# Router products and token turns moved between the out projection's tiles, the norm's root applied per token, two expert quads split during the gather, and Silu in place of Sigmoid

## Chip, core and metric

The kernel runs on one NeuronCore of one Trainium2 chip. The core has a matrix engine (TensorE, PE in the rows; its weight loads are PEld), a vector engine (VectorE, DVE), a scalar engine (ScalarE, ACT), GpSimd (POOL) and a sync engine (SP) that issues most of the DMAs. The metric is the device time of one execution in microseconds. Times inside an execution are counted from the start of the profiled span.

## The reference

Two transformer blocks are computed one after the other on 512 tokens of width 1024. Only the end of the second block is touched by the change: the out projection, the second norm, the router and the experts.

```python
x = x + merged @ w_out[i]                       # the out projection
h = rms_norm_2(x, ffn_norm_gain[i])             # x * rsqrt(mean(x*x) + EPS) * gain
x = x + hierarchical_moe(h, ...)
...
group_logits = ht @ w_group_router + group_bias       # 4 groups, the best one is taken
expert_logits = ht @ w_expert_router + expert_bias    # 16 experts, 2 of the group's 4 are taken
...
a = jnp.einsum('td,edf->tef', ht, w_e_gate)
u = jnp.einsum('td,edf->tef', ht, w_e_up)
hid = jax.nn.silu(a) * u * gates[:, :, None]
out = hid.reshape(t, N_EXPERTS * D_EXPERT) @ w_e_down.reshape(N_EXPERTS * D_EXPERT, d)
```

The root of a token is one number per token. So it can be multiplied in before the matrix products (as the kernel before does) or after them.

## The kernel before

Every f32 product is made of three matmuls: each operand is split into a high part (written by ScalarE as a rounded copy) and a low part (the rest, subtracted by VectorE), and `three` (lines 638 to 640) multiplies low by high, high by high and high by low. Weights come as tiles of 128 by 1024 through a ring; `split_high` (L604, ScalarE) and `split_low` (L631, VectorE) split the tile that comes next while TensorE works on the current one. TensorE writes to four PSUM banks `DP` in turn and waits, before it writes a bank again, until that bank was read. All orders are written out by hand for each engine, and semaphores join them.

The stages that matter here, in order:

1. **Out projection.** Eight tiles of 24 matmuls of 512 columns. After each tile VectorE adds the bank to `X` (L3156), ScalarE squares the sum (L818), and VectorE adds up the squares over the tiles (`norm_add`, L833).
2. **Norm.** After the last tile TensorE sums the squares over the partitions (L840), ScalarE makes the root (Ln and Exp, L848, L851), and for each of the eight feature tiles VectorE multiplies `X` by gain and root (L867), ScalarE copies the high part `HH` (L878), VectorE subtracts for the low part `HL` (L856).
3. **Router.** Three matmuls for each feature tile as it becomes ready (20 outputs wide), a copy of the logits (L2316), four small transposes (L1615). Then a chain of small VectorE steps (`route`, L3206 to L3238) chooses a group for each token and its slot among 7 cells of 128 slots; in it TensorE counts the groups (L1631, L1632). It ends with `SEL` (L3240, L3241), the 0/1 matrix that gathers tokens.
4. **Token turns.** 64 transposes (L1623) of `HH` and `HL`, which stand by features, into `HTOK`, by tokens. TensorE makes them while VectorE runs the route.
5. **Gather.** 128 matmuls (L1644) multiply `HTOK` by `SEL` into `G`; ScalarE copies each bank out (L2339). In the second half of the gather ScalarE splits the four weight tiles of the first quad (L2330), one for each k. Then follow a diagonal product (L1649) and 28 small ones that carry the gates to the slots (L1653).
6. **Experts.** 42 quads in the order of `QUADS`: in each of 7 cells four that make gate and up values of one expert each (kinds 0 to 3, 24 matmuls, `G` times four split tiles) and two for the way down (kinds 4, 5). Two buffers `MW0` and `MW1` hold the split weights of even and odd quads, so the split for quad i+1 may start when quad i-1 is done. In program order ScalarE does, for each i: leave quad i-1 (a Sigmoid of the gate half, L2354, or a copy of the result, L2357), then four high parts for quad i+1. VectorE does: leave quad i-1 (two products that make `HID`, L3284 and L3289, or a subtraction), then four low parts (L3276). After the first quad of a cell TensorE turns the hidden values of the cell before (`turn`, L1679), and ScalarE and VectorE split them (`HT`, L2364 and L3303).
7. **Scatter.** POOL has built the matrix `SELT` (L1108), and 112 matmuls (L1698) bring the results back to the tokens.

The raw expert tiles are brought by SP into `MRAW`, a ring of eight, as soon as the route knows the groups.

Of the kernel before, what the change touches and what calls it, by code (L numbers as in the profile page):

```python
# [42 lines left out]
ROUTE_STEPS = (9, 13, 22, 36, 55)  # L43
# [177 lines left out]
def backbone_kernel(nc, a, out_d):  # L221
# [12 lines left out]
    with ctx:  # L234
# [25 lines left out]
        with ExitStack() as s9:  # L260
            G = sb(s9, "G", [P, 2, CELLS, KT, P], FR)
            HTOK = sb(s9, "HTOK", [P, 2, LAT // P, D], FR)
            HT = sb(s9, "HT", [P, 2, KT, P], FR)

        with ExitStack() as s10:
            GPLACE = sb(s10, "GPLACE", [P, 2, CELLS, KT, P])
            MW1 = sb(s10, "MW1", [P, 2, 4, TILE], FR)
# [29 lines left out]
        def s6_small():  # L297

            return (3 * KT * 20 + 14 * 16 + 64 + 8 + 8 + P + 16 + 16 + 24 + 32 + 8 + 8 + 8 + 32 + 32)
# [65 lines left out]
        with ExitStack() as s6:  # L365
# [15 lines left out]
            GATE8 = sb(s6, "GATE8", [P, 4, 2, 4], FR)  # L381
            GSLOT = sb(s6, "GSLOT", [P, CELLS, 4])
            SEL = sb(s6, "SEL", [P, 4, CELLS * P], FR)
            MW0 = sb(s6, "MW0", [P, 2, 4, TILE], FR)
# [10 lines left out]
        def SIGMOID(i):  # L395

            return TQF[:, D + 256 * (i % 2):D + 256 * (i % 2) + 256]
# [5 lines left out]
        def WEIGHTS2(u):  # L403

            return TQ[:, u % 2, 0:2 * P].rearrange("p (e n) -> p e n", n=P)

# [127 lines left out]
        LOGITS = SQ[0:20, 0, :]  # L534
# [45 lines left out]
        ROUTE_LOGITS, ROUTE_GROUP, ROUTE_CELLS, ROUTE_EXPERT, ROUTE_GATES = ROUTE_STEPS  # L580
        TOKEN_GROUPS = 16
# [447 lines left out]
        def _(sp):  # L1029
# [23 lines left out]
            for i, (c, kind) in enumerate(QUADS):  # L1053
                for t in range(4):
                    j = 4 * i + t
                    if j == RING:
                        sp.wait_ge(mm_done, DENSE_GROUPS)
# [53 lines left out]
        def _(pe):  # L1111
# [486 lines left out]

            for t in range(KT):
# [4 lines left out]
            norm_sum_added(pe, "ffn", LAT)  # L1604


            pe.wait_ge(sem("router_split"), 2)
            for k in range(KT):
                norm_ready("ffn", LAT)(pe, k)
                last = three(pe, XP[0:20, 0, :], RWH[:, k * 20:(k + 1) * 20], RWL[:, k * 20:(k + 1) * 20],  # L1610
                             HH[:, k, 0:LAT], HL[:, k, 0:LAT], k == 0, k == KT - 1)
            last.then_inc(sem("router_made"), 1)
            pe.wait_ge(sem("router_split"), 3)
            for m in range(4):
                last = pe.transpose(XP[:, 0, m * 20:(m + 1) * 20], LOGITS[:, m * P:(m + 1) * P], IDENT[0:20, 0:20])  # L1615
            last.then_inc(sem("router_made"), 1)

            def token_turn(h, m, half):

                group_begin(pe, at)  # L1620
                for i in range(4):
                    x = (HH, HL)[h][:, 4 * half + i, m * P:(m + 1) * P].bitcast(F32)
                    last = pe.transpose(DP[:, bank(at), i * P:(i + 1) * P], x, IDENT)  # L1623
                last.then_inc(mm_done, 1)
                at.n += 1

            assert at.n == DENSE_GROUPS
            for i in range(TOKEN_GROUPS):
                if i == 4:
                    pe.wait_ge(sem("route"), ROUTE_GROUP)  # L1630
                    pe.matmul(XP[:, 1, 0:16], TRI[:, :], RT[:, 3, 0:16], start=True, stop=True)  # L1631
                    pe.matmul(XP[:, 1, 16:32], ONES, RT[:, 3, 0:16], start=True, stop=True).then_inc(sem("router_made"), 1)  # L1632
                token_turn(i // 8, i // 2 % 4, i % 2)

# [4 lines left out]
            for k in range(KT):  # L1639
                for h in range(2):  # L1640
                    for a0, b0 in ((0, LAT), (LAT, CELLS * P)):
                        group_begin(pe, at)
                        for m in range(4):
                            last = pe.matmul(DP[:, bank(at), 0:b0 - a0], HTOK[:, h, m, k * P:(k + 1) * P], SEL[:, m, a0:b0],  # L1644
# [3 lines left out]
            pe.wait_ge(sem("tokens_selected"), 12)  # L1648
            pe.matmul(XP[:, 2, :].rearrange("p (m n) -> p m n", n=P), ONES, DIAG, start=True, stop=True).then_inc(sem("router_made"), 1)  # L1649
# [1771 lines left out]
```

## Time and profile before

| | |
|---|---|
| median of 3 runs | 2665.66 us (2662.23 to 2670.85) |
| profiled execution | 2661.2 us |
| its span | 2659.2 us, so 2.0 us lie around the span |
| mean granted TensorE clock | 0.969 |
| busy: PE, DVE, ACT | 92%, 64%, 41% of the span |

The profile is of one execution. A busy share is an average over stages with different limits, so the rows further down are read stage by stage. The two levels of the TensorE clock are 1.2 and 2.4 GHz, which the profile writes as 0.50 and 1.00.

### The profile page before, as it was taken

To read this page: it belongs to the slowest core of one execution; us is meant where nothing else is said; L and a number is where in the kernel's file an instruction comes from. 1 tells how busy PE (TensorE), PEld (TensorE's weight loads), DVE (VectorE), ACT (ScalarE), POOL (GpSimd) and SP (SyncE) were. 2 spreads that over 40 slices of the span, in tenths; PEclk is the share of its full clock that TensorE was granted. 3 is DMA by queue.
4 is the path that set the end of the run, shared out by engine and by line. 5 is a ranking of instruction groups with operands and counts; after the bars stand their busy time and mean duration, and the time that the engine had idled before them with its cause. 6 is when DMAs were issued, how large, how long until landed. Compare 5 with 4: busy or idle time off the path is not lost. (4 is left out here: it accounts for less than half of the span.)

```text
span 2659.2 us, 32740 instructions
## 1 busy us (share of the span) xinstructions
PE 2456.0 (92%) x12252; PEld 2029.1 (76%) x12252; DVE 1689.5 (64%) x2738; ACT 1088.2 (41%) x1739; POOL 94.3 (4%) x111
## 2 busy tenths in 40 slices
PE   6969899899999998899998899998889999899998
PEld 5865558699999997687776788887766667677776
DVE  7667778775646466655553634446347997569994
ACT  4424443431212133423333422334446663377773
POOL 0000000000000000000000000000001330020000
PEclk8989999899999999999999999998999999999999
DMA  7220004133323332011111222222211222159993
GB/s 254 89 85 1 0 1 166 49 127 127 127 96 127 103 127 87 17 48 48 42 39 48 71 96 100 99 96 79 76 64 44 72 68 71 41 200 343 342 338 137
DMA packets 78131, 275.62 MB, mean 104 GB/s; under 512 B 8800, under 2 KB 9312, under 8 KB 77856
## 3 DMA queue, kind: packets, MB, share of 16 engines
q1 hardware_dynamic: 74016, 265.74, 28.6%
q10 hardware_dynamic: 3968, 7.88, 1.0%
q8 instruction: 97, 1.59, 0.3%
q14 instruction: 50, 0.41, 0.1%
HBM read 271.49 MB, written 2.10 MB: 103 GB/s over the span
## 5 line engine op out<-in xcount | busy, mean ns | idle before, releaser
L638 PE MATMUL DP<-HH,WL 128*128 128x384 f32 (+2 forms) x1408 | 517.7, 368 | 28.9 <-DVE WL L631 21.8
L640 PE MATMUL DP<-HL,WH 128*128 128x384 f32 (+2 forms) x1408 | 504.3, 358 | 0.0
L639 PE MATMUL DP<-HH,WH 128*128 128x384 f32 (+2 forms) x1408 | 504.3, 358 | 0.0
L631 DVE TENSOR_TENSOR WL<-RAW,WH 128x1024 fp32r<-128x1024 f32 x230 | 280.9, 1224 | 217.4 <-ACT WH L604 210.8
L638 PE MATMUL DP<-A,WL 128*128 128x384 f32 (+2 forms) x1072 | 382.0, 356 | 22.6 <-issue 8.3
L639 PE MATMUL DP<-A,WH 128*128 128x384 f32 (+2 forms) x1072 | 378.9, 353 | 0.0
L640 PE MATMUL DP<-A,WH 128*128 128x384 f32 (+2 forms) x1072 | 378.6, 353 | 0.0
L604 ACT ACTIVATE WH<-RAW 128x1024 fp32r<-128x1024 f32 x230 | 241.2, 1051 | 291.5 <-PE DP L640 211.8
L638 PEld LDWEIGHTS DP<-HH,WL 128*128 128x128 f32 x1408 | 267.5, 190 | 67.8 <-DVE WL L631 32.6
L639 PEld LDWEIGHTS DP<-HH,WH 128*128 128x128 f32 x1408 | 267.4, 190 | 29.4 <-issue 5.5
L640 PEld LDWEIGHTS DP<-HL,WH 128*128 128x128 f32 x1408 | 267.1, 190 | 25.5
L638 PEld LDWEIGHTS DP<-A,WL 128*128 128x128 f32 x1072 | 204.1, 190 | 43.1 <-issue 14.7
L768 DVE SCALAR_TENSOR_TENSOR MPROD<-RAW,COND 128x1024 f32<-128x1024 f32 x180 | 220.1, 1223 | 13.2 <-DMA RAW<-in_stream 6.1
L639 PEld LDWEIGHTS DP<-A,WH 128*128 128x128 f32 x1072 | 204.4, 191 | 16.5 <-issue 0.5
L640 PEld LDWEIGHTS DP<-A,WH 128*128 128x128 f32 x1072 | 204.0, 190 | 16.5
L3276 DVE TENSOR_TENSOR MW<-MRAW,MW 128x1024 fp32r<-128x1024 f32 x168 | 196.4, 1230 | 17.9 <-ACT MW L2330 17.7
L2330 ACT ACTIVATE MW<-MRAW 128x1024 fp32r<-128x1024 f32 x168 | 163.9, 1052 | 0.0
L638 PE MATMUL DP<-WH,HL 128*128 128x256 f32 x304 | 93.0, 306 | 18.3 <-issue 17.3
L2611 DVE TENSOR_TENSOR Y<-DP,Y 128x384 f32<-128x384 f32 (+2 forms) x64 | 35.2, 555 | 111.9 <-PE DP L640 111.9
L1898 ACT ACTIVATE SQ<-TQ 128x384 f32<-128x384 f32 (+2 forms) x64 | 33.6, 525 | 163.2 <-DVE TQ L2632 163.2
L638 PE MATMUL DP<-MW,G 128*128 128x512 f32 x224 | 89.7, 400 | 9.3 <-DVE MW L3276 9.2
L1827 ACT ACTIVATE PT<-XP 128x512 f32<-128x512 f32 x88 | 50.9, 593 | 98.8 <-PE XP L1205 54.6
(416 smaller groups left out, 3885.1 us busy)
## 6 DMA issues: line engine op xcount, KB each, us to landing
RAW<-in_stream SPq DMA_DIRECT2D x326, 512.0 KB, 3.3
MRAW<-in_stream SPq DMA_DIRECT2D x168, 512.0 KB, 5.4
MATS<-in_ssm ACTq DMA_DIRECT2D x16, 256.0 KB, 2.6
X<-in_x SPq DMA_DIRECT2D x8, 384.0 KB, 9.9
BW<-in_rel ACTq DMA_DIRECT2D x4, 512.0 KB, 3.4
out<-X SPq DMA_DIRECT2D x8, 256.0 KB, 2.0
COND<-in_cond SPq DMA_DIRECT2D x1, 1024.0 KB, 4.9
CONST<-in_const SPq DMA_DIRECT2D x1, 256.0 KB, 4.9
```

Of the source, the lines that this page charges most:

```text
L604: act.activation(WH[:, nxt.d % WRING, :], RAW[:, nxt.u % RING, :], ACT.Copy).then_inc(hi_done, 1)
L631: dve.tensor_tensor(WL[:, w, :], RAW[:, nxt.u % RING, :], WH[:, w, :].bitcast(F32), ALU.subtract).then_inc(raw_done[nxt.u % RING], 1)
L638: pe.matmul(out, al, bh, start=first, stop=False)
L639: pe.matmul(out, ah, bh, start=False, stop=False)
L640: return pe.matmul(out, ah, bl, start=False, stop=last)
L768: dve.scalar_tensor_tensor(MPROD[:, :], RAW[:, at.u % RING, :], 1.0, COND[:, s, :], ALU.mult, ALU.mult, accum_out=MODT[:, col, s:s + 1]).t ...
L1827: act.activation(PT[:, s % PT_RING, :], XP[:, s % 2, :], ACT.Exp).then_inc(sem("exponentials"), 1)
L1898: act.activation(SQ[:, i % 2, 0:b0 - a0], r, ACT.Square)
L2330: act.activation(MW(i, 0)[:, t, :], MRAW[:, j % ERING, :], ACT.Copy).then_inc(hi_done, 1)
L2611: dve.tensor_tensor(y, DP[:, bank(at), 0:b0 - a0], y, ALU.add).then_inc(bank_free[bank(at)], 1)
L3276: dve.tensor_tensor(MW(i, 1)[:, t, :], MRAW[:, j % ERING, :], MW(i, 0)[:, t, :].bitcast(F32), ALU.subtract).then_inc(sem("expert_taken"), 1)
```

## The change

The gain alone, without the root, is applied to `X` during the out projection, into `AH` and `AL`; the router product and the turn of feature tile t-1 follow tile t of the out projection on TensorE. The root is made per token as a column of four numbers (`GATES5`), multiplies the logits, and travels through the slot products as a fifth column: it becomes the scale of the gate's activation and a factor of the slot's weight. `HTOK` lies in `MW1`, by k, and the gather takes k in the order 0, 4, 1, 5, 2, 6, 3, 7, so that `MW1` becomes free piece by piece and the tiles of quad 1 can be split during the gather as well as those of quad 0. The products for the slots come after quad 0. Silu takes the place of Sigmoid and of one VectorE product. Cut to its core:

```diff
+            def router_product(k):
+                norm_wait(pe, "ffn", "low", k + 1)
+                last = three(pe, XP[0:20, 0, :], RWH[...], RWL[...], AH[:, k, 0:LAT], AL[:, k, 0:LAT], k == 0, k == KT - 1)
+            def token_turns(k):
+                for h in range(2):
+                    group_begin(pe, at)
+                    for m in range(4):
+                        last = pe.transpose(DP[:, bank(at), m * P:(m + 1) * P], (AH, AL)[h][:, k, m * P:(m + 1) * P].bitcast(F32), IDENT)
             for t in range(KT):
                 ...
                     feature_tile(pe, at, HH, HL, c512)
+                if t >= 1:
+                    if t == 1:
+                        pe.wait_ge(sem("router_split"), 2)
+                    router_product(t - 1)
+                    token_turns(t - 1)
-            norm_sum_added(pe, "ffn", LAT)
-            pe.wait_ge(sem("router_split"), 2)
-            for k in range(KT):
-                last = three(pe, XP[0:20, 0, :], ..., HH[:, k, 0:LAT], HL[:, k, 0:LAT], k == 0, k == KT - 1)
+            router_product(KT - 1)
+            norm_wait(pe, "ffn", "added", KT - 1)
+            for m in range(4):
+                last = pe.matmul(XP[:, 2, m:m + 1], TR[:, m * P:(m + 1) * P], ONES[:, 0:1], start=True, stop=True)
...
 ScalarE
             for t in range(KT):
                 split_high(act, at, nxt)
                 wait_read(act, at, 0)
+                act.activation(AH[:, t, 0:LAT], X[:, t, 0:LAT], ACT.Copy, scale=vec("ffn_gain", t))
                 norm_square(act, "ffn", Xk(LAT), LAT, t)
+                if 1 <= t < KT - 1:
+                    token_copied(t - 1)
...
-                if k >= 4:
-                    expert_high(0, k - 4)
+                expert_high(o // 4, o % 4)
...
-                    act.activation(SIGMOID(n), DP[:, i % BANKS, 0:256], ACT.Sigmoid)
+                    if n == 0:
+                        act.wait_ge(sem("route"), ROUTE_SLOTS)
+                    act.activation(SILU(n), DP[:, i % BANKS, 0:256], ACT.Silu, scale=GSLOT[:, c, 4:5])
...
 VectorE
                 add_to_x(t)
+                dve.scalar_tensor_tensor(AL[:, t, 0:LAT], X[:, t, 0:LAT], vec("ffn_gain", t), AH[:, t, 0:LAT].bitcast(F32),
+                                         ALU.mult, ALU.subtract)
+                if t == 1:
+                    dve.tensor_tensor(RWL[:, :], RW[:, :], RWH[:, :].bitcast(F32), ALU.subtract)
-            norm_scale(dve, "ffn", Xk(LAT), LAT, lambda k, s: vec("ffn_gain", k), nil)
...
-                    dve.scalar_tensor_tensor(SIGMOID(n), DP[:, i % BANKS, 0:256], GSLOT[:, c, kind:kind + 1], SIGMOID(n), ALU.mult, ALU.mult)
-                    dve.tensor_tensor(HID[...], DP[:, i % BANKS, 256:512], SIGMOID(n), ALU.mult)
+                    dve.scalar_tensor_tensor(HID[...], DP[:, i % BANKS, 256:512], WEIGHT[:, c, kind:kind + 1], SILU(n), ALU.mult, ALU.mult)
```

In what follows a row gives the line, the operation, what it writes and reads, and the shape. On TensorE, from the end of the router's products to the gather, the order before was this (XP<-HH,RWL and its two followers are the router's product of one feature tile, L1615 the transposes of the logits, L1623 the token turns, L1631 and L1632 the counts, L1644 the gather):

```order
L638 MATMUL XP<-HH,RWL 20x512
L639 MATMUL XP<-HH,RWH 20x512
L640 MATMUL XP<-HL,RWH 20x512
L1615 MATMUL XP<-CONST,SQ 128x20 x4
L1623 MATMUL DP<-CONST,HH 128x128 x16
L1631 MATMUL XP<-RT,TRI 128x16
L1632 MATMUL XP<-RT,CONST 128x16
L1623 MATMUL DP<-CONST,HH 128x128 x16
L1623 MATMUL DP<-CONST,HL 128x128 x32
L1644 MATMUL DP<-SEL,HTOK 128x512 x4
```

Of the changed kernel, from the last matmul of the out projection's last tile (lines 643 to 645 are now those of `three`, L1617 the token turns, L1636 the sums of squares per token, L1640 the transposes of the logits, L1655 the gather):

```order
L645 MATMUL DP<-HL,WH 128x512
L643 MATMUL XP<-A,RWL 20x512
L644 MATMUL XP<-A,RWH 20x512
L645 MATMUL XP<-A,RWH 20x512
L1617 MATMUL DP<-CONST,A 128x128 x8
L643 MATMUL XP<-A,RWL 20x512
L644 MATMUL XP<-A,RWH 20x512
L645 MATMUL XP<-A,RWH 20x512
L1636 MATMUL XP<-CONST,TR 128x1 x4
L1640 MATMUL XP<-CONST,X 128x20 x4
L1617 MATMUL DP<-CONST,A 128x128 x8
L1644 MATMUL XP<-RT,TRI 128x16
```

Eight turns are left ahead of the counts and none behind them; the first four rows behind the tile, three products and eight turns, now stand behind each of the tiles 1 to 7.

On TensorE at the end of the gather, before (L1649 is the diagonal product, L1653 the slot products, DP<-MW,G quad 0):

```order
L1644 MATMUL DP<-SEL,HTOK 128x512 x4
L1644 MATMUL DP<-SEL,HTOK 128x384 x4
L1649 MATMUL XP<-TQ,CONST 128x512
L1653 MATMUL XP<-GATE,SEL 128x8 x28
L638 MATMUL DP<-MW,G 128x512
```

The same products in the changed kernel, between the last three matmuls of quad 0 and the first three of quad 1:

```order
L643 MATMUL DP<-MW,G 128x512
L644 MATMUL DP<-MW,G 128x512
L645 MATMUL DP<-MW,G 128x512
L1665 MATMUL XP<-TQ,CONST 128x512
L1669 MATMUL XP<-GATE10,SEL 128x10 x28
L643 MATMUL DP<-MW,G 128x512
L644 MATMUL DP<-MW,G 128x512
L645 MATMUL DP<-MW,G 128x512
```

The diagonal product and the 28 slot products have moved behind quad 0.

On ScalarE at the end of the gather, before (G<-DP copies a bank out, MW<-MRAW makes high parts, L2345 copies the diagonal product, L2354 is the Sigmoid of a gate half):

```order
L2339 ACTIVATE G<-DP 128x3x128
L2330 ACTIVATE MW<-MRAW 128x1024
L2345 ACTIVATE TR<-XP 128x512
L2330 ACTIVATE MW<-MRAW 128x1024 x4
L2354 ACT_TABLE_LOAD
L2354 ACTIVATE TQ<-DP 128x256
L2330 ACTIVATE MW<-MRAW 128x1024 x4
L2354 ACTIVATE TQ<-DP 128x256
```

And in the changed kernel (L2382 is the Silu of a gate half):

```order
L2366 ACTIVATE G<-DP 128x3x128
L2356 ACTIVATE MW<-MRAW 128x1024
L2371 ACTIVATE TR<-XP 128x512
L2382 ACTIVATE TQ<-DP,GSLOT 128x256
L2356 ACTIVATE MW<-MRAW 128x1024 x4
L2382 ACTIVATE TQ<-DP,GSLOT 128x256
L2356 ACTIVATE MW<-MRAW 128x1024 x4
L2382 ACTIVATE TQ<-DP,GSLOT 128x256
```

The four high parts of quad 1 are gone from here (they stand in the gather), and the first Silu, which reads GSLOT, is now ahead of the high parts of quad 2, as the first Sigmoid was. The table load has moved into the gather, ahead of the copies of the fourth k.

Before, one high part stood behind each k of the gather's second half; now one stands behind each of the eight. Both kernels load 44 tables in all, none of them behind the first gate quad's activation.

## Rows read from the trace of the kernel before

**Rows 1.** Busy time by stretch: length, PE, PEld, DVE, ACT, POOL, granted clock, DMA.
```profile
2277.90:2310.30 32.40, 32.40 (x144) 26.66 (x143) 13.28 (x16) 8.77 (x12) 0.00 (x0) 1.00 0.10 32
2310.30:2317.70 7.40, 1.34 (x3) 0.30 (x2) 5.33 (x13) 3.33 (x5) 0.00 (x0) 0.86 0.00 1
2317.70:2322.40 4.70, 4.64 (x10) 1.01 (x11) 4.59 (x7) 2.17 (x3) 0.00 (x0) 0.50 0.00 0
2368.50:2630.00 261.50, 242.49 (x1066) 193.15 (x1065) 232.56 (x249) 181.66 (x220) 19.18 (x7) 1.00 0.87 316
```
**Rows 2.** Timeline of DVE, norm and route: start, length, then idle before and its releaser.
```profile
2310.56 0.69 DVE L3156 TENSOR_TENSOR X<-DP,X 128x512 f32<-128x512 f32 x1 [4.15 <-PE DP L640]
...
2312.56 0.32 DVE L3168 TENSOR_TENSOR RWL<-RW,RWH 128x160 fp32r<-128x160 f32 x1
...
2316.86 0.75 DVE L856 SCALAR_TENSOR_TENSOR HL<-TQ,NIL,HH 128x512 fp32r<-128x512 f32 x1
...
2329.40 0.23 DVE L3208 TENSOR_TENSOR EL<-XP,ROWS 128x64 f32<-128x64 f32 x1
```
**Rows 3.** Timeline of PE from the token turns to quad 2.
```profile
2329.14 1.97 PE L1623 MATMUL DP<-CONST,HH 128*128 128x128 f32 x16
2331.13 0.40 PE L1631 MATMUL XP<-RT,TRI 128*128 128x16 f32 x2
2331.37 0.38 PE L1632 MATMUL XP<-RT,CONST 128*128 128x16 f32 x2
...
2338.60 26.18 PE L1644 MATMUL DP<-SEL,HTOK 128*128 128x512 f32 x128 [1.54 <-DVE TQ L3244]
2364.62 1.02 PE L1649 MATMUL XP<-TQ,CONST 128*128 128x512 f32 x2
...
2368.52 0.48 PE L638 MATMUL DP<-MW,G 128*128 128x512 f32 x1
...
2380.75 0.50 PE L638 MATMUL DP<-MW,G 128*128 128x512 f32 x1 [0.54 <-DVE MW L3276]
```
**Rows 4.** Timeline of ACT: a table load elsewhere, copies with and without pointer, the gather.
```profile
2020.16 1.28 ACT L2230 ACT_TABLE_LOAD   x1
...
2021.46 0.87 ACT L2180 ACTIVATE PTS<-XP 128x384 f32<-128x384 f32 x2
...
2267.90 0.63 ACT L2300 ACTIVATE HH<-TQ 128x512 fp32r<-128x512 f32 x1 [3.86 <-DVE TQ L3150]
...
2318.43 0.72 ACT L878 ACTIVATE HH<-TQ,NIL 128x512 fp32r<-128x512 f32 x1 [0.94 <-DVE TQ L867]
...
2357.64 1.19 ACT L2339 ACTIVATE G<-DP 128x512 fp32r<-128x512 f32 x2 [0.24 <-PE DP L1644]
```
**Rows 5.** Timeline of POOL and DVE at the start of the experts.
```profile
2368.84 19.18 POOL L1108 TENSOR_SCALAR SELT<-TR,SLOT 128x512 fp32r<-128x512 f32 x7 [170.50 <-PE XP L1653]
...
2381.61 5.04 DVE L3276 TENSOR_TENSOR MW<-MRAW,MW 128x1024 fp32r<-128x1024 f32 x4
```
**Rows 6.** Timeline of all engines around one leaving of a gate quad, in the last cell.
```profile
2571.09 0.39 ACT L2354 ACTIVATE TQ<-DP 128x256 f32<-128x256 f32 x1 [2.26 <-PE DP L640]
...
2571.37 3.90 ACT L2330 ACTIVATE MW<-MRAW 128x1024 fp32r<-128x1024 f32 x4
2571.51 0.48 DVE L3284 SCALAR_TENSOR_TENSOR TQ<-DP,GSLOT,TQ 128x256 f32<-128x256 f32 x1 [0.86 <-ACT TQ L2354]
...
2572.02 0.42 DVE L3289 TENSOR_TENSOR TQ<-DP,TQ 128x256 f32<-128x256 f32 x1
...
2572.46 4.63 DVE L3276 TENSOR_TENSOR MW<-MRAW,MW 128x1024 fp32r<-128x1024 f32 x4
...
2577.14 0.50 PE L638 MATMUL DP<-MW,G 128*128 128x512 f32 x1 [0.61 <-DVE MW L3276]
```
**Rows 7.** The same, behind the turned halves of the cell: ACT, then DVE.
```profile
2584.34 3.90 ACT L2330 ACTIVATE MW<-MRAW 128x1024 fp32r<-128x1024 f32 x4
...
2585.43 4.63 DVE L3276 TENSOR_TENSOR MW<-MRAW,MW 128x1024 fp32r<-128x1024 f32 x4
```

More of the change, by code:

```diff
@@ L42 @@
 ERING = 8
-ROUTE_STEPS = (9, 13, 22, 36, 55)
+ROUTE_STEPS = (10, 14, 23, 37, 56, 58)
 VEC = {}
@@ L1603, in _ @@
                     feature_tile(pe, at, HH, HL, c512)
-            norm_sum_added(pe, "ffn", LAT)
-            pe.wait_ge(sem("router_split"), 2)
-            for k in range(KT):
[L1609 to L1612, printed above, removed]
+                if t == KT - 1:
+                    assert at.n == DENSE_GROUPS + TURNED_BESIDE
@@ L1614, in _ @@
             for m in range(4):
-                last = pe.transpose(XP[:, 0, m * 20:(m + 1) * 20], LOGITS[:, m * P:(m + 1) * P], IDENT[0:20, 0:20])
+                last = pe.transpose(XP[:, 0, m * 20:(m + 1) * 20], LOGITS[:, m // 2, m % 2 * P:m % 2 * P + P], IDENT[0:20, 0:20])
             last.then_inc(sem("router_made"), 1)
[L1618 to L1633, printed above, removed]
+            token_turns(KT - 1)
+            pe.wait_ge(sem("route"), ROUTE_GROUP)
@@ L1636, in _ @@
+            pe.matmul(XP[:, 1, 0:16], TRI[:, :], RT[:, 3, 0:16], start=True, stop=True)
+            pe.matmul(XP[:, 1, 16:32], ONES, RT[:, 3, 0:16], start=True, stop=True).then_inc(sem("router_made"), 1)
             for b in range(BANKS):
@@ L1638, in _ @@
             pe.wait_ge(sem("tokens_selected"), 8)
-            for k in range(KT):
+            for k in GATHER_ORDER:
                 for h in range(2):
@@ L1643, in _ @@
                         for m in range(4):
-                            last = pe.matmul(DP[:, bank(at), 0:b0 - a0], HTOK[:, h, m, k * P:(k + 1) * P], SEL[:, m, a0:b0],
+                            last = pe.matmul(DP[:, bank(at), 0:b0 - a0], HTOK(k, h)[:, m * P:(m + 1) * P], SEL[:, m, a0:b0],
                                              start=(m == 0), stop=(m == 3))
@@ L2330, in expert_high @@
                 act.activation(MW(i, 0)[:, t, :], MRAW[:, j % ERING, :], ACT.Copy).then_inc(hi_done, 1)
-            for k in range(KT):
-                if k == 2:
+            for o, k in enumerate(GATHER_ORDER):
+                if o == 3:
                     act.wait_ge(sem("route"), ROUTE_EXPERT)
                     act.activation(RT[:, 6, 0:16], RT[:, 6, 0:16], ACT.Exp).then_inc(sem("route_exp"), 1)
+                    act.preload_act_table(ACT.Silu)
                 for h in range(2):
@@ L2353, in quad_left @@
                         act.wait_ge(sem("hidden_made"), n - 1)
-                    act.activation(SIGMOID(n), DP[:, i % BANKS, 0:256], ACT.Sigmoid).then_inc(sem("expert_sigmoid"), 1)
+                    if n == 0:
+                        act.wait_ge(sem("route"), ROUTE_SLOTS)
+                    act.activation(SILU(n), DP[:, i % BANKS, 0:256], ACT.Silu, scale=GSLOT[:, c, 4:5]).then_inc(sem("expert_silu"), 1)
                 else:
```

148 lines of the change are left out of this document (86 added, 62 removed).

## The prediction

> **What bounds the kernel now.** I read the stages around the change first (busy time by stretch), then the timelines of the engines that end the waits in them. The rest of the kernel, up to the out projection's first tile, issues the same work in the same order and is left alone.
>
> In the out projection TensorE is the bound: 144 matmuls of 512 columns fill 32.40 of 32.40 us at the full clock, 0.225 us each and 5.4 us a tile [rows 1]. So whatever is put between its tiles lengthens it. Behind it the bound is a chain: the last addition starts at 2310.56 [rows 2], the gather at 2338.60 [rows 3], 28.04 us later. In it TensorE had 1.34 us of work in 7.40 us and then ran 4.70 us at clock 0.50 [rows 1]. The turns cost nothing there, since VectorE's route runs meanwhile (2329.40 to 2338.60, [rows 2, 3]). The gather is TensorE's: 26.18 us without a gap [rows 3], with ScalarE 0.24 us idle in a pair of copies even where it also splits a tile [rows 4]. In the expert loop TensorE is busy 242.49 of 261.50 us and VectorE 232.56 [rows 1]: neither is full, because they hand over to each other. One round shows it: the Sigmoid at 2571.09, the high parts from 2571.37, the low parts from 2572.46 (4.63 us), the quad at 2577.14 after 0.61 us of waiting [rows 6].
>
> **The change part by part.**
>
> *Between the tiles.* Three router matmuls of 512 columns, 3 x 0.225 = 0.68 us, and eight turns at (2331.13 - 2329.14)/16 = 0.124, 0.99 us [rows 1, 3]: 1.67 us behind each of the tiles 1 to 7. Six of these lie ahead of the last tile's end: 10.0 us. (The seventh runs while the last tile is added and split.) The first has a wait too: the low part of the router's weights is queued on VectorE behind the addition and the low part of tile 1, so TensorE waits for addition 0.69, gain copy 0.72, low part 0.75, weights' low part 0.32 and their handovers, 2.7 us in all [rows 2, 4] (0.72, not 0.63, because the gain is a pointer). Tile 2 stands behind that wait. ScalarE's and VectorE's added work in a round, about 1.9 us (gain copy 0.72, two copies of turns 1.19) and 0.75, fits beside a round of now 7.1 us, and the split tile is ready early. Together the last tile ends 12.7 us later.
>
> *From the last tile to the gather.* Removed: eight rounds of scaling and splitting, and the wait for the root ahead of them. Now: addition 0.69, gain copy 0.72, low part 0.75, last router product 0.68, together 2.84 us; four sums per token at 0.24 (the distance of two like pairs, 2331.13 and 2331.37 [rows 3]), 0.96; Ln and Exp of four columns, for which the nearest small row is 0.23 each [rows 2]; handovers, an estimated 0.4; the logits' product with the root, 0.26. That is 4.95 us to the step that started at 2329.40, and the route from there is unchanged, 9.20 us. Sum 14.2 for 28.0: 13.8 us saved. With the 12.7 above the gather starts 1.1 us earlier. This is the heart of it: the turns were hidden behind the route, and are now paid between the tiles.
>
> *What the gather meets.* With the turns gone TensorE has nothing from the counts (done at 2331.75 in the old numbering) to the gather at 2338.60, 6.9 us [rows 3]. Before, a stretch of 7.40 us with 1.34 us of work was followed by 4.70 us at half clock [rows 1]. So I let the gather start cold: half of 4.70 is lost, a little less for its 384-column matmuls, 2.2 us (bounds 0 and 2.7). On this a rule is weighed. The Trainium skill, TensorE: Matmul & The Clock Gate, section What's actually happening, says that the count of cold matmuls varies from run to run and is not to be fitted; by it this term would be dropped, and the sum be 2.2 less. The row is of this kernel, so it stays.
>
> *ScalarE in the gather.* Eight high parts instead of four: the 0.24 us of slack says that they fit. The table load, off the path before, now stands in it: 1.28 us, and the next operation starts 1.30 after its start [rows 4]. With Exp ScalarE falls 1.5 us behind; a bank is wanted again three groups after it is written, 3 x 26.18/32 = 2.45 us, of which a copy behind a high part uses about 1.3 (an estimate from these rows). So 1.1 is covered and 0.4 us is lost (bounds 0 and 1.5). The Trainium skill, ScalarE: Activation LUTs, section What ACT_TABLE_LOAD costs, speaks against this place: about 2.66 us for each switch, a drain included. By it TensorE would lose some 1.8 us here; no drain shows behind the load in these rows, so 0.4 stands.
>
> *Quads 0 to 4.* Before: gather's end 2364.62, slot products to 2368.52 (3.90), quad 2 at 2380.75, 16.13 us behind the gather [rows 3]. Now quad 0 waits for the last copies (1.19 for two, the last one about 0.75 behind the matmul [rows 4]), runs 5.45 (24 x 0.225, the first a little longer), then the slot products 3.90. Quad 1 follows at once, its tiles split: that is the gain meant. But ScalarE leaves quad 0 with a Silu that waits for the slot weights, and quad 2's high parts are queued behind that Silu. From the end of the slot products: two small VectorE steps and handovers 0.7, Silu to the first high part 0.37, that part 1.05, four low parts 5.04 (not 4.63, while POOL runs its 19.18 us [rows 5]), handovers 0.1: 7.25. So quad 2 starts 0.75 + 5.45 + 3.90 + 7.25 = 17.35 us behind the gather, 1.2 later than before; TensorE waits there 1.8 us instead of 0.54. With one more low set under POOL, 1.3 us at quad 4 (bounds -1.3, if the slots were there in time, and 2).
>
> *Silu.* 28 products of VectorE go, 2572.02 - 2571.51 = 0.51 us each [rows 6], 14.3 us of busy time. What of it reaches the end? At 2572.46 the low parts start when the product has ended (2572.44), but also when the first high part has (2571.37 + 1.05 = 2572.42) [rows 6]: with the product gone ScalarE holds them at the same time. Behind the turned halves the first high part ends at 2584.34 + 1.05 = 2585.39, and VectorE starts at 2585.43 [rows 7]: 0.04 to gain. Behind a way-down quad there is no Sigmoid. So I count nothing in the loop (bounds 0 and 14.3), but the last gate quad, whose hidden values TensorE turns at once, ends its leaving about 0.35 earlier. Against it: Silu reads its scale by a pointer, 0.72 - 0.63 = 0.09 us [rows 4], in one chain of each cell from 1 to 6, 0.5. No row shows a Silu; Sigmoid's 0.39 with the pointer's 0.09 is the nearest. Net 0.15.
>
> Sum: -1.1 + 2.2 + 0.4 + 1.3 + 0.15 = +2.95, about +3 us. Against the profiled execution, 2661.2, that is 2664.2. This execution lies 4.5 below the median of the runs, 2665.66, to which the same change gives **2668.6 us**, 0.1% slower. A measurement of this kernel can tell about 0.3%, 8 us, from no change; so the forecast is no change.
>
> **The rivals.**
> 1. *VectorE's relief comes through.* If the low parts in the loop wait for VectorE rather than for the high part, the 28 x 0.51 = 14.3 us come off: 2668.6 - 14.3 + 0.35 = 2654.7. For it: VectorE is busy 89% of the loop, and the 0.61 us wait names it. Against it: the two ends 0.02 and 0.04 us apart [rows 6, 7]. It decides from half of them, 0.3 us a leaving.
> 2. *Slower: the clock falls in the out projection.* The wait of 2.7 us behind tile 1 and the many short turns let TensorE drop to 0.50 there. The stretch is some 43 us of work, so at worst 43 us: 2711. It decides once 16 us of it run at half clock; one drop like that of 4.70 us is only 2.4. Against it: turns and counts in the old order follow each other without a gap at 0.124 us, and the stall is less than half of the one that went before the old drop.
> 3. *The forecast's losses stay away.* Clock kept ahead of the gather and slot weights in time for the quad 2 split: 2.2 and 2.6 less, 2663.8. For it: nothing; a run with one of the two is 2666.
> 4. *Nothing gets faster, ScalarE falls behind.* If each k of the gather took ScalarE 0.5 us more than TensorE, 4 us: 2672.6.
>
> **How the numbers follow.** Forecast 0.70, rival 1 0.06, rival 2 0.05, rival 3 0.13, rival 4 0.06. The likeliest case gives 2668.6. Its bounds, with the runs' own spread of 4.3 us to either side, reach from 2660 (cold start and quad terms at their low ends) to 2677 (table, quads, clock and Silu at their high ends, rival 4 in it). Rival 3 lies inside; rivals 1 and 2 and part of the spread stay out, under 2 in 10. Faster by over 0.3%: rival 1, 0.06. Slower by over 0.3%: rival 2 and the top of the forecast's spread, 0.10. The rest, 0.84, is no change.
>
> **What would show it.** Right: a wait of 2.5 to 3 us behind tile 1; tiles 7.1 us apart; the gather 14 us behind the last addition and its first 4 to 5 us at clock 0.50; a first Silu held until after the slot products; quad 2 about 17 us behind the gather; cells of the experts' loop as long as before, low parts starting when the first high part ends. Wrong: cells shorter by a microsecond or more (rival 1), clock below 1.00 between the tiles (rival 2), or a gather without gap and cold start (rival 3). A Silu far from 0.48 us, or a table load among the quads, would break the sum altogether.

## The result, and the profile after

The changed kernel takes 2671.59 us in the median (2667.49 to 2677.17, 14 runs), the kernel before 2664.9 us beside it (2660.72 to 2673.01, 14 runs). The ratio of after to before is 1.0024, with a 95% interval of 1.0015 to 1.0032: some 6.7 us slower, below what was taken as the bound of a change (0.3%). Forecast were 2668.6 us and no change.

The profiled execution of after has a span of 2671.6 us, 12.4 us more than the one of before. Of these, 5.2 us lie ahead of the first addition of the out projection (2277.12 for 2271.96), where the two programs do the same. In the 14 profiles of this study that addition stands anywhere between 2271.5 and 2288.0, and one kernel profiled twice (turns_spread) has it at 2279.17 and 2274.22. So from here on I count from the first addition to the end of the span: 387.24 us before, 394.48 after, and 386.84 and 394.28 in a second profile of each. The change costs 7.2 to 7.4 us there, which fits the 6.7 of the medians.

Busy time by stretch of the changed kernel, columns as in [rows 1]:

```profile
2287.50:2290.15 2.65, 2.65 (x9) 2.13 (x7) 0.68 (x1) 1.68 (x3) 0.00 (x0) 0.52 0.00 0
2290.15:2329.40 39.25, 39.25 (x195) 31.44 (x194) 16.63 (x29) 14.85 (x24) 0.00 (x0) 1.00 0.04 14
2336.30:2344.25 7.95, 1.04 (x5) 0.96 (x5) 6.19 (x27) 0.36 (x1) 0.00 (x0) 0.50 0.00 0
2344.25:2348.80 4.55, 4.55 (x13) 3.94 (x14) 3.42 (x20) 1.09 (x2) 0.00 (x0) 0.58 0.90 294
2379.40:2383.43 4.03, 4.03 (x31) 3.79 (x29) 0.00 (x0) 0.60 (x1) 0.00 (x0) 0.85 0.01 4
2383.43:2389.10 5.67, 5.67 (x15) 4.44 (x16) 4.40 (x6) 4.25 (x5) 5.36 (x3) 0.50 0.12 35
```

The clock is at or near 0.50 in three places where TensorE has much to do: behind the wait at tile 1 (0.52), at the gather's start (0.58) and, falling in the slot products (0.85), in quad 1 (0.50). Only the second was in the forecast. In the third row, which holds the counts ahead of the gather, the clock is at 0.50 too, but TensorE has only 1.04 us of work there. Between the later tiles TensorE is busy without a gap at full clock (39.25 of 39.25 us). The wait itself and what follows, on TensorE (start, length, then the idle time before and its releaser):

```profile
2285.59 0.41 PE L643 MATMUL XP<-A,RWL 128*20 128x512 f32 x1 [2.56 <-DVE RWL L3206]
2286.29 1.56 PE L1617 MATMUL DP<-CONST,A 128*128 128x128 f32 x8
2294.92 1.03 PE L1617 MATMUL DP<-CONST,A 128*128 128x128 f32 x8
2336.33 0.61 PE L1644 MATMUL XP<-RT,TRI 128*128 128x16 f32 x2 [1.09 <-DVE RT L3234]
2344.25 14.04 PE L1655 MATMUL DP<-SEL,MW 128*128 128x512 f32 x59 [6.88 <-DVE TQ L3278]
2373.36 0.50 PE L643 MATMUL DP<-MW,G 128*128 128x512 f32 x1 [0.58 <-ACT G L2366]
2379.40 4.17 PE L1669 MATMUL XP<-GATE,SEL 128*128 128x10 f32 x28
2398.43 0.49 PE L643 MATMUL DP<-MW,G 128*128 128x512 f32 x1 [1.12 <-DVE MW L3310]
2409.61 1.03 PE L1693 MATMUL XP<-CONST,TQ 128*128 128x128 f32 x8
2641.98 26.37 PE L1714 MATMUL DP<-SELT,G 128*128 128x512 f32 x112 [1.50 <-DVE G L3327]
```

VectorE gives the ends of the tiles (L3184 adds a tile) and the start of the route (LOGIT, the logits' product with the root):

```profile
2283.07 0.69 DVE L3184 TENSOR_TENSOR X<-DP,X 128x512 f32<-128x512 f32 x1
2285.22 0.32 DVE L3206 TENSOR_TENSOR RWL<-RW,RWH 128x160 fp32r<-128x160 f32 x1
2294.44 0.69 DVE L3184 TENSOR_TENSOR X<-DP,X 128x512 f32<-128x512 f32 x1 [3.74 <-PE DP L645]
2301.48 0.69 DVE L3184 TENSOR_TENSOR X<-DP,X 128x512 f32<-128x512 f32 x1 [1.89 <-PE DP L645]
...
2329.58 0.69 DVE L3184 TENSOR_TENSOR X<-DP,X 128x512 f32<-128x512 f32 x1 [4.80 <-PE DP L645]
2334.18 0.24 DVE L3240 TENSOR_TENSOR LOGIT<-XP,GATES 128x80 f32<-128x80 f32 x1 [1.76 <-ACT GATES L2343]
...
2383.61 0.23 DVE L3340 TENSOR_REDUCE GSLOT<-XP 128x35 f32<-128x70 f32 x1 [8.09 <-PE XP L1669]
2383.87 0.59 DVE L3341 TENSOR_TENSOR WEIGHT<-GSLOT 128x28 f32<-128x28 f32 x1
...
2386.01 5.05 DVE L3310 TENSOR_TENSOR MW<-MRAW,MW 128x1024 fp32r<-128x1024 f32 x4 [0.39 <-ACT MW L2356]
```

On ScalarE the table load in the gather and the first Silu:

```profile
2357.57 1.28 ACT L2362 ACT_TABLE_LOAD   x1
2358.86 1.85 ACT L2366 ACTIVATE G<-DP 128x512 fp32r<-128x512 f32 x4
...
2384.56 0.47 ACT L2382 ACTIVATE TQ<-DP,GSLOT 128x256 f32<-128x256 f32 x1 [3.96 <-DVE WEIGHT L3341]
```

Stage by stage, in all kernels profiled (us; "add" is L3156, L3184 after, "turn" the first turn of hidden values; ratio to the kernel before, with its interval; "again" is a second profile of the same kernel):

| kernel | first to last add | to gather | to first turn | to scatter | to end | sum | ratio |
|---|---|---|---|---|---|---|---|
| before | 38.60 | 28.04 | 59.55 | 232.21 | 28.84 | 387.24 | |
| before_again | 38.55 | 28.05 | 59.55 | 231.85 | 28.84 | 386.84 | |
| after | 52.46 | 14.67 | 65.36 | 232.37 | 29.62 | 394.48 | 1.0024 (1.0015 to 1.0032) |
| after_again | 52.45 | 14.63 | 65.32 | 232.30 | 29.58 | 394.28 | |
| weights_early | 48.06 | 14.19 | 64.74 | 232.32 | 29.56 | 388.87 | 1.0011 (0.9999 to 1.0023) |
| slots_first | 52.48 | 14.64 | 62.03 | 232.35 | 29.57 | 391.07 | 1.0018 (1.0005 to 1.0032) |
| turns_back | 47.10 | 16.23 | 63.66 | 232.29 | 29.53 | 388.81 | 1.0003 (0.9991 to 1.0014) |
| silu_alone | 38.57 | 28.08 | 59.53 | 231.80 | 29.59 | 387.57 | 1.0010 (0.9999 to 1.0021) |
| filled_gap | 52.46 | 14.62 | 62.42 | 232.47 | 29.59 | 391.56 | 1.0011 (1.0000 to 1.0022) |
| aligned | 52.42 | 14.63 | 65.26 | 232.21 | 29.45 | 393.97 | 1.0025 (1.0015 to 1.0035) |
| moved_back | 42.70 | 15.86 | 60.35 | 232.25 | 29.44 | 380.60 | 0.9975 (0.9959 to 0.9991) |
| moved_back_again | 42.75 | 15.86 | 60.36 | 232.37 | 29.53 | 380.87 | |
| turns_spread | 42.74 | 14.38 | 61.94 | 231.96 | 28.81 | 379.83 | 0.9978 (0.9965 to 0.9992) |
| turns_spread_again | 42.75 | 14.21 | 61.90 | 232.23 | 28.89 | 379.98 | |

The ratios hold the jitter ahead of the first addition too, and tell steps of 2 us apart badly; the stages of the profiles, which repeat within 0.4 us in the sum and in each stage for the four kernels profiled twice, are what the verdicts below rest on. The other kernels have one profile each.

### The profile page after: what moved, and what is told of

It reads as the page before. It is cut to its first block and busy times, and to the rows that moved or that the text cites. A ratio compares the mean times of both kernels' runs of the same rounds, so it can differ in the third digit from the quotient of the medians.

```text
span 2671.6 us, 32714 instructions
## 1 busy us (share of the span) xinstructions
PE 2467.6 (92%) x12258; PEld 2038.5 (76%) x12258; DVE 1673.6 (63%) x2704; ACT 1087.6 (41%) x1739; POOL 91.0 (3%) x111
```

## The experiments

**after_again**, the changed kernel a second time.

> The changed kernel once more, unaltered, for a second profile. The first had four stretches at clock 0.50 behind the change's own places: 2.7 us behind the wait of 2.56 us at tile 1, the counts, 4.5 us at the gather's start, and 5.5 us from the last slot products into quad 1. If they belong to the program (theory A), all four are here again within 1 us, the gather starts 67 us and the first turn of hidden values 132.5 us behind the first addition. If they were chance (theory B), one or two of them are missing, and each that is missing shortens its stage by 1.5 to 2.5 us. The first addition stood at 2277.12, 5.2 us later than in the kernel before, though the program ahead of it is the same: if that is only where transfers land, it moves by some microseconds here too; if it belongs to the changed program, it is again within 1 us of 2277.

52.45, 14.63, 65.32 us, the sum 394.28, and the same three stretches at half clock: tile 2 ended 11.38 us behind tile 1, the gather's first 4.8 us ran at 0.61, quad 1's first 6 us at 0.51. Theory A holds: all of it came again in a second execution. The first addition stood at 2276.12, which left open whether its place belongs to the changed program; the runs below, from 2271.5 to 2288.0, say no.

**weights_early.**

```diff
             for t in range(KT):
+                if t == 1:
+                    dve.wait_ge(sem("router_split"), 1)
+                    dve.tensor_tensor(RWL[:, :], RW[:, :], RWH[:, :].bitcast(F32), ALU.subtract)
                 split_low(dve, nxt)
                 ...
-                if t == 1:
-                    dve.wait_ge(sem("router_split"), 1)
-                    dve.tensor_tensor(RWL[:, :], RW[:, :], RWH[:, :].bitcast(F32), ALU.subtract)
```

> The low part of the router's weights is made ahead of tile 1's addition instead of behind its low part; nothing else changes. Theory A (the wait behind tile 1 costs itself and the drop of the clock behind it): the wait of 2.56 us goes, the eight turns behind it take 0.8 us instead of 1.2 and the six matmuls after them 0.225 us instead of 0.43; first to last addition 4.2 us shorter than in the changed kernel (52.46 us there, so 48.3), time about 2667. Theory B (the drop comes from the many short turns, not from the wait): the clock falls at the first turns all the same, 2.6 us are won, time about 2669. Theory C (the wait is taken over by the copies of the turns, which hold the next split back): nothing is won, 2671.6.

Time 2668.01 us. On TensorE behind tile 1 no wait stands any more, and the eight turns take 1.04 us instead of 1.56:

```profile
2293.74 0.40 PE L643 MATMUL XP<-A,RWL 128*20 128x512 f32 x1
...
2294.43 1.04 PE L1617 MATMUL DP<-CONST,A 128*128 128x128 f32 x8
```

First to last addition is 4.40 us shorter: the wait (2.56), the half clock behind it (eight turns and six matmuls, 1.6), and 0.2 that isn't accounted for. Theory A: the turns stayed and the drop of the clock went with the wait. Another 1.1 us came in the two stages behind, where quad 1's first 6 us ran at 0.76 instead of 0.51; that wasn't aimed at.

**slots_first.**

```diff
+            slot_weights()
             for b in range(BANKS):
                 wait_read(pe, at, b + 1)
 ...
                 quad(i, c, kind)
-                if i == 0:
-                    slot_weights()
```

> The diagonal and slot products stand ahead of quad 0 again, as in the kernel before; quads 0 and 1 are still both split in the gather. Theory A (their place behind quad 0 costs the time between gather and first turn: the first Silu and behind it the high parts of quad 2 wait for the slot weights, and quad 1 starts at half clock): quad 2 starts some 16.7 us behind the gather's last matmul instead of 19.1, the first turn of hidden values 3.5 us earlier against the gather than in the changed kernel (65.36 us behind its start there, so 61.9), time about 2668. Theory B (quad 1's slow start was the cost, and the narrow slot products let the clock fall wherever they stand): quad 0 starts at half clock instead, about 1 us is won. Theory C (ScalarE and POOL set the pace of the first quads anyway): no more than 0.5 us.

Time 2669.72 us; gather to first turn 62.03 us, 3.33 less than after. Theory A in its size. TensorE's slot products, the first Silu, and what VectorE does behind it; then the slot products and quad 0 as stretches:

```profile
2370.81 3.59 PE L1666 MATMUL XP<-GATE,SEL 128*128 128x10 f32 x28
...
2380.03 0.47 ACT L2381 ACTIVATE TQ<-DP,GSLOT 128x256 f32<-128x256 f32 x1 [7.55 <-PE DP L645]
...
2380.60 0.48 DVE L3319 SCALAR_TENSOR_TENSOR TQ<-DP,WEIGHT,TQ 128x256 f32<-128x256 f32 x1 [5.31 <-ACT TQ L2381]
2381.48 5.04 DVE L3309 TENSOR_TENSOR MW<-MRAW,MW 128x1024 fp32r<-128x1024 f32 x4 [0.40 <-ACT MW L2355]
```

```profile
2370.30:2374.20 3.90, 3.90 (x32) 3.42 (x30) 1.23 (x1) 2.08 (x4) 0.00 (x0) 1.00 0.39 143
2374.20:2379.70 5.50, 5.50 (x26) 4.56 (x26) 0.83 (x2) 0.00 (x0) 5.13 (x4) 1.00 0.29 98
```

The Silu now follows quad 0 at once. But look at the 5.31 us for which VectorE has nothing: quad 2 uses quad 0's buffer, so its split can't start ahead of quad 0's end, however early quad 1 was split. From quad 0's start to the first turn it takes 2404.08 - 2374.26 = 29.82 us, and 29.63 in the kernel before (2398.15 - 2368.52), which splits only quad 0 ahead. The second quad split in the gather gained nothing here.

**turns_back.**

```diff
-        TURNED_BESIDE = 2 * (KT - 2)
+        TURNED_BESIDE = 0
                     router_product(t - 1)
-                    token_turns(t - 1)
 ...
-            token_turns(KT - 1)
+            for k in range(2):
+                token_turns(k)
             pe.wait_ge(sem("route"), ROUTE_GROUP)
             ...
+            for k in range(2, KT):
+                token_turns(k)
```

> All 64 token turns and their 16 copies stand behind the router again, beside VectorE's route, as in the kernel before; the router's products stay between the tiles of the out projection. Theory A (turns cost TensorE 0.99 us a tile between the tiles and nothing beside the route, and keep the clock up ahead of the gather): additions of tiles 2 to 7 stand 6.1 us apart instead of 7.03, last addition to gather stays at 14.7 us, the gather starts at clock 1.00 without the 2.4 us of its cold start; 5.8 + 2.4 = 8.2 us won, time about 2663.4. Theory B (the copies, 16 of about 0.6 us, can't start until the route's first exponential, and the gather waits for them): last addition to gather grows by 1 to 2 us, 6.5 us won, 2665. Theory C (the clock is not helped by the turns): cold start as in the changed kernel, 5.8 us won, 2666.

Time 2664.94 us. Tiles 6.13 us apart, first to last addition 5.36 us shorter, and the gather starts at clock 1.00; but it stands 16.23 us behind the last addition, 1.56 later than in after. That is the size of theory B. On TensorE, then VectorE's copy of the counts:

```profile
2326.96 3.67 PE L1617 MATMUL DP<-CONST,A 128*128 128x128 f32 x16
...
2331.14 6.26 PE L1617 MATMUL DP<-CONST,A 128*128 128x128 f32 x48
2338.62 1.56 PE L1657 MATMUL DP<-SEL,MW 128*128 128x512 f32 x6 [1.22 <-ACT MW L1767]
...
2331.41 0.17 DVE L3253 COPY COUNT<-XP 128x16 f32<-128x16 f32 x1 [2.19 <-PE XP L1645]
```

Its reason holds only in part. The gather waits last for a copy, but the last part of SEL came only 0.7 us ahead of it (2337.90), because the first 16 turns take 3.67 us, at half clock, for 1.97 in [rows 3], and hold up the counts: VectorE waits 2.19 us for them, 1.20 in after.

**silu_alone**, on the kernel before: `ACT.Silu` for `ACT.Sigmoid`, and one product of VectorE for two.

> The kernel before with one part of the change alone: Silu in place of Sigmoid, and so one VectorE product fewer for each of the 28 gate quads; no pointer scale, all else as before. Theory A (the low parts wait for ScalarE's first high part, which ends together with the product that is gone): the experts' cells stay at 36.9 us, only the last gate quad ends 0.35 us earlier; first addition to the end of the span 387.2 us as in the kernel before less 0.35, time as before within 1 us. Rival (VectorE's relief comes through): up to 0.51 us a gate quad, cells of 34.9 us, 14.3 us in all, time about 2651.

Time 2667.9 us, the same as before. One leaving in the sixth cell, ScalarE and VectorE, to be read beside [rows 6], which are of the same place (the sixth cell, not the last, as their heading has it):

```profile
2578.34 0.38 ACT L2354 ACTIVATE TQ<-DP 128x256 f32<-128x256 f32 x1 [2.21 <-PE DP L640]
2578.62 3.89 ACT L2330 ACTIVATE MW<-MRAW 128x1024 fp32r<-128x1024 f32 x4
...
2578.76 0.48 DVE L3286 SCALAR_TENSOR_TENSOR TQ<-DP,GSLOT,TQ 128x256 f32<-128x256 f32 x1 [0.80 <-ACT TQ L2354]
2579.70 4.63 DVE L3276 TENSOR_TENSOR MW<-MRAW,MW 128x1024 fp32r<-128x1024 f32 x4 [0.47 <-ACT MW L2330]
```

VectorE is done at 2579.24 and now waits 0.47 us for ScalarE's first high part (2578.62 + 1.05). The low parts start 1.36 us behind the activation, as in [rows 6] (1.37). Theory A. First turn to scatter got 0.41 us shorter, but before_again has that stage at 231.85 with Sigmoid, since its cells were shorter (36.82 to 36.92 us, for 36.85 to 36.94 in before and 36.91 to 36.96 here). So the stage doesn't show a gain. The wait ahead of the last turn of hidden values does, in before and then here:

```profile
2614.93 1.09 PE L1679 MATMUL XP<-CONST,TQ 128*128 128x128 f32 x8 [1.46 <-DVE TQ L3289]
```

```profile
2621.72 1.09 PE L1679 MATMUL XP<-CONST,TQ 128*128 128x128 f32 x8 [1.00 <-DVE TQ L3286]
```

It is 1.46 us in before_again too, so the last gate quad gives 0.46 (forecast 0.35). The end of the span came 0.75 us later behind the scatter, because the last transfer of the output landed later (3.9 us behind the last addition, 3.1 before).

**filled_gap**: `keep_clock(pe, 18, XP[:, 2, :])` between the counts and the gather, 18 matmuls whose results nothing reads.

> The changed kernel with 18 more matmuls of 512 columns, whose results nothing reads, on TensorE between the counts and the gather, where it sat idle for 6.9 us. Theory A (the gather's cold start is a price of the idle time): the fill runs some 6 us and ends ahead of the gather, which starts at clock 1.00 and reaches the last copy 2.2 to 2.5 us sooner (28.5 us there, 26.0 in the kernel before, 26.8 with the turns back beside the route); time about 2669.3. Theory B (the clock falls in the gather for another reason, the load of transfers or the first bank waits): no change, 2671.6. Theory C (the time won comes back in quads 0 to 2, since ScalarE and the slot weights hold them): the first turn of hidden values moves by less than 1 us against the gather's start, 2671.

Time 2669.58 us. On TensorE (the fill, the gather's start, quad 0), then the gather as a stretch:

```profile
2336.61 6.16 PE L759 MATMUL XP<-HH 128*128 128x512 f32 x18
2343.62 2.58 PE L1656 MATMUL DP<-SEL,MW 128*128 128x512 f32 x11 [0.85 <-DVE TQ L3279]
...
2370.99 0.50 PE L643 MATMUL DP<-MW,G 128*128 128x512 f32 x1 [0.58 <-ACT G L2367]
```

```profile
2343.60:2370.40 26.80, 26.48 (x128) 23.06 (x128) 13.17 (x35) 23.19 (x40) 0.00 (x0) 1.00 0.76 274
```

The gather runs at 1.00 and starts no later. Gather to first turn is 2.94 us shorter. Theory A, with a smaller price: quad 0 starts 27.37 us behind the gather's start instead of 29.11, so the cold start cost 1.74 us and not 2.2 to 2.5. The other 1.2 us came behind it, where the clock stayed at 1.00 through the slot products and was 0.71 over the next 5.9 us; that wasn't aimed at.

**aligned**: a tile `PAD` of eight numbers ahead of `SEL`.

> The changed kernel with 32 bytes of padding ahead of SEL, MW1 and SELT, which brings them back to the addresses modulo 64 that they had in the kernel before: the change's new small tiles had moved them by 608 bytes, nine and a half times 64. In the changed kernel matmuls of 512 columns that read one of the three run at 0.234 us each (the scatter, odd quads), others at 0.227. Theory A (the address is the cause): scatter 25.7 us instead of 26.4, odd quads 5.45 us instead of 5.6, the gather 0.5 us shorter; some 1.2 to 1.5 us in all from the first addition to the end (394.4 us in two profiles of the changed kernel), time about 2670.3. Theory B (the pace comes from something else, such as transfers at the same time or HTOK's new place): the same pace, 394.4 us, 2671.6.

Time 2671.06 us, 393.97 us in the stages. The scatter took 26.27 us instead of 26.37, and a matmul of the odd quads 0.232 us instead of 0.233. That is no gain: with the same padding the scatter took 26.27 in moved_back and 26.36 in moved_back_again. Theory A fell for these 32 bytes; see turns_spread.

**moved_back**: weights_early, slots_first and aligned, with the turns beside the route but those of tile 0 behind the last tile and of tile 1 ahead of the counts.

> A version that keeps the change's gain per token, router products between the tiles, both quads split in the gather and Silu, and takes back what the runs so far showed to cost time: the low part of the router's weights made early, the turns beside the route (feature tile 0 behind the last tile, 1 ahead of the counts, the others behind them), the slot products ahead of quad 0, and the padding. Theory A (the prices add up): first to last addition 42.6 us, gather 14.6 us behind it, first turn 59.6 us behind the gather's start, scatter 232.3 us behind that, end 28.9 us later: 378 us from the first addition to the end, for 387.2 in the kernel before and 394.4 in the changed one; time about 2655.5, 0.35% faster than before. Theory B (one of the gains is taken up by another wait, in the gather's start by the copies or in quads 2 to 4 by ScalarE): 380 to 382 us, 2658 to 2660.

Time 2658.51 us, 0.9975 of before (interval clear of 1, though the step is under the 0.3% taken as the bound of a change). The sum is 380.60 (380.87 in **moved_back_again**), some 6 us less than in both profiles of the kernel before. Theory B: the gather waited 1.11 us for the copies, and the first turn came 60.35 us behind it instead of 59.6.

```profile
2330.16 13.23 PE L1658 MATMUL DP<-SEL,MW 128*128 128x512 f32 x64 [1.11 <-ACT MW L1767]
```

**turns_spread**: one more pair of turn groups ahead of the counts, and 104 numbers of padding instead of 8.

> The version with the parts moved back, in two things altered. First, three pairs of turn groups instead of two are ahead of the counts (feature tiles 0 and 1 behind the last tile, 2 ahead of the counts), since the gather there waited 1.11 us for the last copies while the last SEL was ready 1.4 us earlier. Second, the padding is 416 bytes instead of 32, so that SEL, MW1 and SELT lie 1024 bytes behind their addresses in the kernel before instead of 640. Theory A (copies were the wait; the address matters at 1024): the gather 14.7 us behind the last addition instead of 15.86, the scatter's 112 matmuls 25.7 us instead of 26.27 and the odd quads' matmuls as fast as the even ones'; 378.5 us from the first addition to the end, for 380.6 without the two and 387.2 in the kernel before; time about 2656.5. Theory B (the address isn't the cause of the pace): the scatter stays at 26.3, 379.3 us, 2657.3. Theory C (the turns at half clock hold the route up through the counts): the gather stays 15.5 us or more behind the last addition.

Time 2659.88 us (0.9978). The gather came 14.38 us behind the last addition (theory A), the scatter fell to the time of before, and a matmul of the odd quads took 0.228 us. Scatter of aligned, then of turns_spread:

```profile
2644.05 26.27 PE L1715 MATMUL DP<-SELT,G 128*128 128x512 f32 x112 [1.50 <-DVE G L3328]
```

```profile
2630.19 25.64 PE L1717 MATMUL DP<-SELT,G 128*128 128x512 f32 x112 [1.50 <-DVE G L3331]
```

What was won so went again between gather and first turn, 61.94 us for 60.35: quad 0 ran at clock 0.69 over its first 5.5 us. So the slot products ahead of quad 0 don't keep the clock up by themselves, as slots_first had let me think. In turns_back, where they stand behind quad 0, it stayed at 1.00 through them and quad 1, so their place alone doesn't decide it. The last runs ask whether the fall belongs to the kernel.

**before_again, moved_back_again, turns_spread_again.**

> The kernel before once more, unaltered. Stage by stage as in its first profile within 0.2 us from the first addition to the end (387.2 us), the clock at 1.00 in its slot products and its first quad; if the clock falls there in this execution, some 1 to 2 us longer, what happens there is a matter of the execution and not of the kernel. The first addition may stand anywhere between 2271 and 2288, where the profiles so far had it: in the program ahead of it nothing differs between the kernels.

> The version with the parts moved back, unaltered, for a second profile. In the first the clock stayed at 1.00 from the slot products through quad 1. If the fall seen in the version with the turns spread belongs to the execution (theory A), it can be here this time: the first quad then takes 6.9 us instead of 5.4, and the first turn of hidden values stands 61.9 us behind the gather's start instead of 60.35. If it belongs to the kernel (theory B), nothing changes: 60.35, 380.6 us from the first addition to the end.

> The version with the turns spread, unaltered, for a second profile. In the first the clock fell to 0.50 in the last slot products and quad 0 (0.69 over that quad), and the first turn of hidden values stood 61.94 us behind the gather's start. Theory A (it belongs to the execution): it may be gone, 60.3 us, 378.3 us from the first addition to the end instead of 379.8. Theory B (it belongs to the kernel, by when the products fall behind the gather's start): the same fall again, 61.9 us, 379.8.

before_again: 386.84 us, the clock at 1.00 in slot products and quad 0 as before; first turn to scatter was 0.36 us shorter, more than the 0.2 expected. moved_back_again: the clock stayed up again (theory B there). turns_spread, the start of the gather and quad 0 in its first execution, then in the second:

```profile
2336.29:2341.00 4.71, 4.71 (x23) 4.17 (x24) 3.26 (x19) 2.83 (x5) 0.00 (x0) 1.00 0.90 309
2366.80:2372.30 5.50, 5.50 (x19) 4.38 (x19) 0.82 (x2) 0.00 (x0) 5.18 (x4) 0.69 0.29 95
```

```profile
2331.18:2336.00 4.82, 4.82 (x16) 4.21 (x17) 3.43 (x20) 1.53 (x3) 0.00 (x0) 0.65 0.80 263
2361.68:2367.18 5.50, 5.50 (x33) 4.81 (x33) 1.35 (x3) 0.00 (x0) 3.65 (x3) 1.00 0.30 104
```

One program, and the clock fell at the quad in one execution and at the gather's start in the other, so where it falls there belongs to the execution; the two cost about the same (379.83 and 379.98). What differs ahead of it is this: in the first the 40 turns ahead of the gather ran at half clock in part (6.23 us), and TensorE then waited 0.95 us for VectorE; in the second they took 4.56 us, it waited 2.44, and the gather started slow. Whether the longer wait is the reason isn't shown.

## Why the prediction came out as it did

That nothing beyond 0.3% would change held, and so did the heart of the argument: turns that the route had hidden were paid between the tiles. The sum was too small: 2.95 us forecast, 7.24 measured in the profiles, 6.7 in the medians. That the verdict held all the same is owed to the width of the bound, 8 us. The 4.3 us that were missing: 1.2 between the tiles, 0.4 up to the gather, 1.9 from there to the first turn, 0.8 in the scatter and behind it. The step that failed in most of them is one: TensorE was let run at full clock behind the wait at tile 1, in the counts and in quad 1, and it ran at half. Step by step:

- *Between the tiles*: 12.7 forecast, 13.87 measured (tile 1 to tile 7: 46.51 us for 32.64). The wait (2.7; 2.56) and the insertions (tiles 7.1 apart; 7.03) were right. What failed is that the step let TensorE run at full clock behind the wait. It ran at half in the turns and for 2.7 us in tile 2, 1.6 us lost. This was rival 2's mechanism with one drop, not the 16 us of half clock that it needed. weights_early took wait and drop away together.
- *From the last tile to the gather*: 13.8 saved forecast, 13.37 measured. Up to the step that started at 2329.40 it took 5.01 us (4.95 forecast, whose terms add up to 4.92). The route behind it was not unchanged: 9.66 us for 9.20, since the counts ran at half clock and VectorE had their result 0.43 us later. With the term above the gather stood 0.5 us later instead of 1.1 earlier.
- *What the gather meets*: cold start 2.2 and table 0.4 forecast. Quad 0 started 29.11 us behind the gather's start; the terms give 26.0 + 2.2 + 0.4 + 0.75 = 29.35. filled_gap shows the idle time as the cause and 1.74 us as the cold start's price (2.2 forecast). The Trainium skill, TensorE: Matmul & The Clock Gate, section What's actually happening, has the count of cold matmuls vary from run to run. The two executions of turns_spread agree with it (1.00 and 0.65 at the gather's start); in both of the changed kernel the cold start was there, so the row was the better price.
- *The table*: TensorE waited 0.29 us for ScalarE's copy behind it, once (0.4 forecast). The copies went on 1.29 us after the load's start. The Trainium skill, ScalarE: Activation LUTs, section What ACT_TABLE_LOAD costs, gives 2.66 us with a drain, by which, as an estimate, some 1.8 us were to be lost. The measurement decides: no drain shows here.
- *Quads 0 to 4*: +1.3 forecast, and this step failed. The chain was right (first Silu held 3.96 us by the slot weights, quad 2's split behind it), but it was not what TensorE waited for. The clock fell in the slot products and quad 1, so the 28 products and the diagonal took 4.5 instead of 3.9 and quad 1 ran 8.25 instead of 5.45. Quad 2 then followed it without the wait of 1.8 that was forecast, some 19 us behind the gather instead of 17.35; and since the Silu behind the slow quad 1 was late, quad 3's split came late, a wait of 1.12 us at 2398.43. Gather to first turn grew by 5.81 instead of 3.9. Of quad 1 following at once I wrote "that is the gain meant"; slots_first shows that it is none.
- *Silu*: +0.15 forecast, 0.16 measured from first turn to scatter (0.45 in the second pair of profiles). That the two agree is luck, since the same stage of the kernel before differs by 0.36 between its own two profiles. The Silu with the pointer took 0.47 us (0.48 forecast). Rival 1 is refuted by silu_alone.
- *Scatter*: put at nothing in the forecast, 0.70 us, from the new addresses (last section).

What decides whether the clock falls at the slot products stays open. Rival 3 (losses stay away) and rival 4 (0.29 us instead of 4) did not come about.

## What to carry to other kernels

Work that lies beside another engine's chain can be free, as the turns were, and moving it "earlier" between the tiles of the busiest engine makes it dear (5.36 us in turns_back): ask first what covers it now. With two buffers, work done ahead for round 1 doesn't speed up round 2, which waits for round 0 to free its buffer. And a small late operand can cost more than its wait: behind RWL, 2.56 us of waiting became 4.2 with the half-clock time that followed.

## What was not expected of the hardware

The address of a matmul's moving operand (SELT in the scatter, MW1 in odd quads) seems to matter for its pace. In the changed kernel SEL and SELT lie 608 bytes further than in the kernel before, and MW1 608 bytes behind the place where MW0 lay. With 608 bytes the scatter's 112 matmuls took 26.37 us, with 640 bytes 26.27 (26.36 in moved_back_again), with 1024 bytes 25.64, as in the kernel before (25.67). In odd quads the pace was 0.233 us a matmul with 608 bytes, 0.232 with 640, and 0.227 to 0.228 with 1024 and before; even quads kept 0.227 to 0.229 throughout. The 1024 bytes were tried in turns_spread alone (two executions), which also moved one pair of turn groups, some 300 us ahead of the scatter. Which of the bits of the address decides isn't settled by three places.

The clock fell while TensorE was busy without a gap: in the 28 products of 10 columns behind quad 0 it granted 0.85 over 4.03 us of 4.03, then 0.50 over the next 5.67. In slots_first the same 28 products stayed at 1.00, and so they did behind quad 0 in turns_back.
